# GpSimd's low parts of the weight pieces: one instruction of 1024 columns instead of two of 512 outside the MLPs

## The edit

GpSimd's low part of a piece was made in one instruction of 128x1024 for the pieces of the two MLPs and in two instructions of 128x512 for all other split pieces, the signal behind the second. Now all of them are made in one instruction. Piece 0 keeps its half, whose other half another engine makes.

```diff
                 for m in range(made[0], until):
                     if m not in PLAIN_PIECES:
                         pool.wait_ge(high_made, SPLITS[m] + 1)
-                        cuts = 1 if m // 4 in MLP_TILES else 2
                         if m == 0:
                             nc.gpsimd.tensor_tensor(low(0)[:, :HALF], raw(0)[:, :HALF], read(high(0))[:, :HALF],
                                                     ALU.subtract).then_inc(low_made, 1)
                             continue
-                        for cut in range(cuts):
-                            part = slice(cut * PIECE // cuts, (cut + 1) * PIECE // cuts)
-                            ins = nc.gpsimd.tensor_tensor(low(m)[:, part], raw(m)[:, part], read(high(m))[:, part], ALU.subtract)
+                        ins = nc.gpsimd.tensor_tensor(low(m), raw(m), read(high(m)), ALU.subtract)
                         ins.then_inc(low_made, 1)
                 made[0] = until
```

## The program it belongs to

```python
# first block: per layer  h += mixer(rmsnorm(h)); h += mlp(rmsnorm(h))
#   layer 0: attention   qkv = h @ w_qkv (1024x3072), banded softmax attention, @ w_o
#   layer 1: recurrence  u = h @ w_in (1024x2048) + b, conv of width 4, gates, linear scan, @ w_o
#   mlp:     z = relu(h @ w1); (z * z) @ w2            # 1024x4096, 4096x1024
# second block, layer 0: delta-rule recurrence (r, k, v, g projections, chunked state), @ w_out
#               layer 1: differential attention (k, v, q, gate projections), @ w_out
#   after each:  h += rms_norm(y);  g = sigmoid(h @ ple_gate); h += rms_norm(g * (p @ ple_w))
```

## Baseline

| | |
|---|---|
| time before, median of 3 runs | 1110.44 us (1109.1 to 1110.68) |
| the profiled execution | 1111.03 us, span 1108.9 us |
| TensorE matmul busy | 1062.8 us, 96% |
| VectorE busy | 492.8 us, 44% |
| ScalarE busy | 548.6 us, 49% |
| GpSimd busy | 727.4 us, 66% |
| chain that ended last | PE 83%, DVE 8%, ACT 6%, issue 2% |

### Its profile

The page is one execution under the profiler, slowest core; times in us unless marked ns, Lnnn a source line. Parts: engine busy times, 40 slices in busy tenths (PEclk is TensorE's granted clock), DMA queues, the critical chain, the costliest instruction groups (busy, mean ns, idle before and its releaser), DMA issues.

```text
span 1108.9 us, 20367 instructions
## 1 busy us (share of the span) xinstructions
PE 1062.8 (96%) x8598; PEld 881.3 (79%) x8598; DVE 492.8 (44%) x676; ACT 548.6 (49%) x875; POOL 727.4 (66%) x452
## 2 busy tenths in 40 slices
PE   9999999999999999999998999899998999999896
PEld 8788898899979879999885445598977787787675
DVE  2125276332246956342137348444568344223433
ACT  7447365444456865454432123221345367468734
POOL 6976458998857599988870006320139777896863
PEclk9999999999999999999999999999999999999999
DMA  9562345555545545555565343200013454543241
GB/s 362 214 229 74 129 157 174 190 189 189 190 153 194 198 151 183 188 189 190 190 205 165 113 140 133 98 4 4 5 38 133 155 206 149 174 166 119 95 149 51
DMA packets 45865, 167.31 MB, mean 151 GB/s; under 512 B 5616, under 2 KB 5872, under 8 KB 45456
## 3 DMA queue, kind: packets, MB, share of 16 engines
q1 hardware_dynamic: 43328, 156.97, 41.7%
q0 software_dynamic: 2448, 9.05, 2.4%
HBM read 164.95 MB, written 1.05 MB: 150 GB/s over the span
## 4 chain that ended last, share of the span: by engine, by line
PE 83%; DVE 8%; ACT 6%; issue 2%; DVEq 0%; ACTq 0%
PE psum L435 29%; PE psum L472 19%; PE psum L690 15%; PE psum L2206 5%; PE psum L447 3%; PE psum L245 1%; PE psum L2352 1%; ACT high_r L940 1%; PE psum L208 1%; PE psum L1978 1%; PE psum L2432 1%; PE psum L2096 1%; PE psum L2106 1%; PE psum L2270 1%; ACT arena L982 0%
## 5 line engine op out<-in xcount | busy, mean ns | idle before, releaser
L776 POOL TENSOR_TENSOR ring_r<-ring,high_r 128x512 fp32r<-128x512 f32 (+1 forms) x372 | 648.6, 1775 | 146.9 <-ACT high_r L940 134.2
L940 ACT CAST high_r<-ring 128x1024 fp32r<-128x1024 f32 x249 | 256.5, 1049 | 184.4 <-DMA ring<-w 184.3
L472 PE MATMUL psum<-x_high,high_r 128*128 128x256 f32 x640 | 182.4, 285 | 2.8 <-DVE x_low L309 2.8
L472 PE MATMUL psum<-x_low,high_r 128*128 128x256 f32 x640 | 181.1, 283 | 0.0
L472 PE MATMUL psum<-x_high,ring_r 128*128 128x256 f32 x640 | 181.0, 283 | 0.0
L662 DVE TENSOR_TENSOR arena<-arena 128x512 f32<-128x512 f32 x32 | 48.6, 1520 | 193.6 <-ACT arena L638 193.5
L472 PEld LDWEIGHTS psum<-x_high,high_r 128*128 128x128 f32 x640 | 122.7, 192 | 4.1 <-issue 2.5
L472 PEld LDWEIGHTS psum<-x_low,high_r 128*128 128x128 f32 x640 | 122.7, 192 | 0.5
L472 PEld LDWEIGHTS psum<-x_high,ring_r 128*128 128x128 f32 x640 | 122.7, 192 | 0.0
L435 PE MATMUL psum<-high_r,x_high 128*128 128x512 f32 x256 | 103.0, 402 | 5.5 <-DVE x_low L305 5.4
L435 PE MATMUL psum<-ring,arena 128*128 128x512 f32 x232 | 104.0, 603 | 2.1 <-DVE arena L1577 2.1
(11 more groups left out here) (348 smaller groups left out, 1844.4 us busy)
## 6 DMA issues: line engine op xcount, KB each, us to landing
ring<-w SPq DMA_DIRECT2D x288, 512.0 KB, 3.3
row<-rows POOLq DMA_DIRECT2D x14, 512.0 KB, 5.5
arena<-relt SPq DMA_DIRECT2D x2, 1536.0 KB, 11.0
h<-x SPq DMA_DIRECT2D x1, 1024.0 KB, 5.1
arena<-lora POOLq DMA_DIRECT2D x2, 512.0 KB, 5.9
out<-h SPq DMA_DIRECT2D x2, 512.0 KB, 2.6
con<-consts SPq DMA_DIRECT2D x1, 529.0 KB, 4.7
arena<-pT POOLq DMA_DIRECT2D x2, 256.0 KB, 3.5
```

The source lines that it names most:

```text
L472: ins = nc.tensor.matmul(out, a, b, start=(k == 0 and q == 0), stop=(k == KT - 1 and q == 2))
L776: ins = nc.gpsimd.tensor_tensor(low(m)[:, part], raw(m)[:, part], read(high(m))[:, part], ALU.subtract)
L940: nc.scalar.copy(high(m), raw(m)).then_inc(high_made, 1)
```

## Forecast, written ahead of the run

TensorE, busy 96% of the span, was taken to bound the kernel, twice waiting for serial VectorE chains. Losses of 2.5, 1.5 and 1 us gave 1110.4 + 5 = 1115.5 us, range 1109.5 to 1124 us.

## Measured

New time over old: 1.0068, so slower.

The changed kernel took 1119.44 us, median of four runs (1119.0 to 1120.56), against 1110.56 us before: a ratio of 1.0068, 95% interval 1.0046 to 1.009, slower by 8.9 us. Repeated later, beside seventeen other runs of before with a median of 1113.44 us, it took 1119.21 us, ratio 1.0054 (1.0037 to 1.0072): slower by 5.8 us.

A forecast was written before the change was run, and what follows sets the result against it.

The forecast's parts named there:

- GpSimd gains, and none of it counts: GpSimd outside the MLPs: one instruction per piece saves 30 us over 122 pieces, none of it on TensorE's path.
- The way to a faster kernel: Before the serial VectorE chains: GpSimd clears its backlog, the 3.74 us wait shrinks by some 2.5 us, 1108 us; faster 0.10.
- The price of one meeting: Each VectorE instruction that meets a whole GpSimd piece instead of a half can lose about 1.0 us more.
- Supply bounds the meetings: Recurrence's output: few pieces arrive, six from 825.96 us; six instructions met halves, about three will meet pieces.
- Where the output chain loses: VectorE's row after the recurrence, 836 to 852 us: about three meetings with pieces, +2.5 us, all passed on to TensorE.
- The convolution: Recurrent block: 24 VectorE instructions averaging 958 ns, VectorE nearly full, +1 us exposed.
- The second block's normalizations: Near 905 us and 1045 us: two or three meetings of VectorE instructions with pieces, +1.5 us.
- the largest term: The +2.5 us forecast for VectorE's output row of the recurrence, 836 to 852 us, all passed on.

## Review

### Why the prediction was right, and where its terms missed

**The main cause.** The kernel is slower, by 8.9 us at first (1119.44 against 1110.56 us) and by 5.8 us in the repeat (1119.21 against 1113.44 us), because a VectorE instruction with two inputs in SBUF (and some with one, such as the one of 128x16) is held until the GpSimd subtraction under way ends, and that subtraction now lasts about 2.4 us instead of 1.24 us. Two serial VectorE chains, the convolution of the recurrent block and the output chain of the delta-rule recurrence, pass this on to TensorE, which stands 1.9 us and 5.5 us in two waits that were not there. Shown by undoing: with halves again for the pieces beside just these two chains, and whole pieces everywhere else, both waits are gone and the kernel took 1113.07 us against 1119.21 us for the full change beside it, 6.1 us back. Between the two traces, 3.1 us of that lie in the two chains' stretches and the one behind; the other 3.1 us lie in two rows of products that ran at the lower clock in one trace and not in the other, and whether the change brings that about is open. With GpSimd's subtraction replaced by a memset around the output chain, no instruction of that chain was held and its stretch fell from 51.7 to 40.5 us, below the 47.7 us of the kernel before.

**GpSimd gains, and none of it counts.** Forecast: 30 us less work for GpSimd, none on the path. Measured: 27 us less busy (727.4 to 700.4 us), kernel slower. Right. The way to a faster kernel, a backlog cleared before the chains begin, did not happen, as there was none: GpSimd had stood idle for 15.8 us, waiting for ScalarE's rounded pieces, when seven pieces came at 825.2 us, in the middle of the output chain. They ended at 845.0 us, against 845.3 us before.

**The price of one meeting.** Forecast: 1.0 us more each, taken from an instruction of 128x16 under halves (1.33 us) and one of 128x2 under whole pieces (2.35 us). Measured: the decay of the state went from 0.92 to 2.05 us, the products with a row from 2.32 and 2.19 to 3.40 and 3.26 us. Right, to 0.15 us.

**Supply bounds the meetings.** Forecast: the chain meets fewer whole pieces than halves, since few pieces come while it runs. It read six pieces, from 825.96 us; there were seven, from 822.4 us, as the first two halves lay ahead of the window that it read. Before, eleven instructions of the output chain were held, for 10.2 us in all (duration less the 0.42, 0.18 or 1.22 us that each takes alone); after, seven, for 13.5 us. Right, and the reason why a hold of twice the length did not double the time held.

**Where the output chain loses.** Forecast: +2.5 us between 836 and 852 us, at the wait of 3.74 us that was there. Measured: +4.0 us (2.4 us in the repeat), and at another place. The part that the forecast counted went the other way: its six instructions that met halves were held for 6.3 us in all, after the change two of them met pieces and were held for 4.2 us, and the old wait shrank by 2.5 us to 1.3 us, the very gain that the forecast had named as the way to a faster kernel. The seven pieces met VectorE earlier, at 825 to 845 us, where five instructions took 5.4 us longer; TensorE's loss is a new wait of 5.5 us for the state's decay. The forecast counted only the instructions behind the state and left out those of the state itself and the ones between them. That its size came near that of the repeat, at another wait, is luck. It also left out the granted clock: behind the 5.5 us wait TensorE ran 48 small products in 2.10 us instead of 1.27 and twelve large ones in 4.94 us instead of 2.97, at 0.50 to 0.62 of full speed, 1.2 us more than the drop that the kernel before had there.

**The convolution.** Forecast: +1 us of VectorE's longer instructions exposed, with VectorE nearly full there. VectorE was busy 26.2 of the stretch's 36.1 us, so it wasn't; its last six instructions counted. Measured: +2.1 us. They took 9.19 us instead of 6.93, and TensorE, which had no wait there before, stood 1.9 us. This term was half of what was measured: before, the last of the six ended 0.3 us ahead of the product that needs it, so nearly all of the 2.3 us came through.

**The second block's normalizations.** Forecast: +1.5 us. Measured: 2.2 us, +1.4 us behind the output chain and +0.8 us in the last attention. Behind the chain, the four instructions that add the normalized output to `h` went from 4.77 to 6.93 us in their row; in the last attention, one of 128x8 went from 0.85 to 1.82 us.

The sum came out at 5 us where 8.9 and, in the repeat, 5.8 us were measured. Direction, mechanism and the price of one meeting held; the largest term named the wrong wait, the convolution's was half of what was measured, and the clock had no term.

The Trainium skill, GPSIMD Engine Reference, section Specifications, says that GpSimd shares its SBUF interfaces with VectorE and contends with VectorE instructions that have two SBUF inputs or run in a two-port mode. The traces agree: under GpSimd's subtraction the instruction with two SBUF inputs took 2.05 us, and the one of the same shape with PSUM and SBUF inputs 0.42 us, as when GpSimd was idle.

What stays open: the kernel with halves beside the convolution alone took 1115.46 us, some 2 us less than its stretches explain, and the one with halves around the output chain alone 1117.83 us, some 2 us more. Lower granted clocks in single executions are of this size (1.4 and 1.6 us in one trace), but what draws them out was not tested. The 2.2 us of the second block's normalizations are still there with halves beside the two chains alone (63.8 and 133.1 us) and not in the kernel before, which has halves everywhere outside the MLPs (62.0 and 132.3 us); halves in just these two places were not run.

### What to carry to other kernels

The width of a background instruction on GpSimd is a latency for VectorE. Where a serial VectorE chain runs beside it, halves beat wholes although they cost GpSimd 10% more; where the neighbour is a stretch that TensorE bounds, longer holds can cost nothing, as in the two MLPs here, where VectorE was busy 27 us longer at the same length (their pieces were whole in both kernels, so the width itself was not varied there). Going on to quarters gained nothing (1110.18 us), as GpSimd then cost 3.19 us a piece and TensorE waited 3.6 us for pieces. To find such chains, look for VectorE instructions on tiny operands that last as long as one GpSimd instruction (1.33 us for 128x16), and count how many in a row stand before a TensorE wait.

### What the runs showed of the hardware

- GpSimd's memset of 128x1024 (0.95 us each) held no VectorE instruction (ten with two SBUF inputs ran beside it at their own length), its subtraction of 128x1024 held those with two SBUF inputs that started under it. Whether it is the reads that collide is not shown, as only these two kinds were seen.
- The two engines take turns. A VectorE instruction that waits gets in between two GpSimd instructions and holds the next one: in the trace before, twelve halves took 19.31 us beside the chain, 1.61 us each, against 1.24 us each where VectorE was busy for 4.4 of 14.9 us (twelve in 14.93 us from 950.88 us on).
- VectorE's reduction of 128x1024 (1.22 us) and its elementwise instructions with a PSUM input were not lengthened by GpSimd's subtraction in any of the eight traces.
- A wait of TensorE doesn't by itself settle the clock behind it. The 5.5 us wait was followed by products at a granted clock of 0.50 to 0.62. But the 120 products behind one and the same wait of 1.3 us took 27.5 us at a clock of 1.00 in the change's first trace and 29.07 us in its repeat, where the clock was 0.89 from 920 to 935 us; and the 32 products behind one wait of 2.1 us took 15.5 us in the changed kernel and 13.97 us with halves beside both chains.
